# Retrieval start of a two-layer trunk: tile 0 normalized in the merge stage, first two queries split between tile 0 and the other tiles, score buffer by head

## What was changed

- In `merge`, VectorE adds only tile 0 to the residual, takes its statistics, waits for the gain and bias and normalizes it. The adds of the other tiles, their statistics and scaling move to the start of `retrieve`, ahead of the choice for unit 0; their bias add moves behind that choice.
- Queries are made in ten jobs instead of the nine of before: heads 0 and 1 for tile 0 alone, heads 2 to 7 for all tokens, then heads 0 and 1 for tiles 1 to 3. Three jobs (0, 1 and 2) run before the rows; the other seven run between the rows of units 0 to 6. The weights of jobs 8 and 9 are loaded again, so that a layer loads ten heads' weights instead of eight. Job 1 has a weight buffer of its own, in a part of the score buffer that is written later.
- The score buffer is laid out by head and side first and tile second; turned tiles go to banks 6, 7, 4, 5.

```diff
+OUT_ORDER = [(t, h) for t in range(NT) for h in range(2)]
+OUT_BANK = (6, 7, 0, 3, 1, 4, 2, 5)
...
@@ merge, VectorE
-                for n, (t, h) in enumerate(order):
-                    dve.wait_ge(o_full, n + 1)
-                    xs = x[:, t, h * 512:(h + 1) * 512]
-                    nc.vector.scalar_tensor_tensor(xs, xs, ALPHA, banks[out_bank[n]][:, :], ALU.mult,
+                for h in range(2):
+                    dve.wait_ge(o_full, h + 1)
+                    xs = x[:, 0, h * 512:(h + 1) * 512]
+                    nc.vector.scalar_tensor_tensor(xs, xs, ALPHA, banks[OUT_BANK[h]][:, :], ALU.mult,
                                                    ALU.add).then_inc(o_out, 1)
-                    if h == 1:
-                        dve.wait_ge(o_out, n + 1)
-                        stats_of(dve, x[:, t, :], stats[:, t], moments1[:, t], var_eps[:, t:t + 1], ln_done, 4 * t)
+                dve.wait_ge(o_out, 2)
+                stats_of(dve, x[:, 0, :], stats1[:, 0], moments1[:, 0], var_eps1[:, 0:1], ln_done, 0)
+                dve.wait_ge(gb_in, 16)
+                dve.wait_ge(rstd_done, 1)
+                step(nc.vector.tensor_scalar(x[:, 0, :], x[:, 0, :], moments1[:, 0, 0:1], rstd1[:, 0:1],
+                                             ALU.subtract, ALU.mult))
+                step(nc.vector.tensor_tensor(x[:, 0, :], x[:, 0, :], gb1[:, 0, :], ALU.mult))
+                step(nc.vector.tensor_tensor(x[:, 0, :], x[:, 0, :], gb1[:, 1, :], ALU.add))
@@ retrieve
-        scores = sb("scores", [P, NT, 2 * RH, NK])
+        scores = sb("scores", [P, 2 * RH, NT, NK])
+        wq_1 = scores[:, 10:16].rearrange("p s t k -> p (s t k)")[:, 0:2 * (DC + 1) * P].rearrange(
+            "p (s c k) -> p s c k", s=2, c=DC + 1)
...
+        jobs = [(0, 0, P), (1, 0, P)] + [(head, 0, T) for head in range(2, RH)] + [(0, P, T), (1, P, T)]
+        BEFORE = 3
+
+        def weights_of(job, s):
+            return wq_1[:, s] if job == 1 else wq[:, s]
+
+        def turn_bank(n):
+            return banks[(6, 7, 4, 5)[n % 4]]
@@ SyncE
-                for h in range(RH):
+                for job, (head, _, _) in enumerate(jobs):
                     for s in range(2):
-                        if h >= 1:
-
-                            sp.wait_ge(s_full[s], h + 1)
-                        sp.dma_start(wq[:, s], w_q[layer, 2 * h + s]).then_inc(w_full[s], 16)
+                        if job >= 2:
+
+                            sp.wait_ge(s_full[s], 1 if job == 2 else job)
+                        sp.dma_start(weights_of(job, s), w_q[layer, 2 * head + s]).then_inc(
+                            w1_full if job == 1 else w_full[s], 16)
@@ VectorE
+                def copies(job, s):
+                    head, a, b = jobs[job]
+                    dve.wait_ge(s_full[s], job + 1)
+                    nc.vector.tensor_copy(scores[:, 2 * head + s, a // P:b // P, :],
+                                          banks[2 + s][:, a:b].rearrange("p (t k) -> p t k", k=NK)).then_inc(s_out[s], 1)
+                    dve.wait_ge(s_out[s], job + 1)
...
-                step(scale(0))
-                step(nc.vector.tensor_tensor(x[:, 0, :], x[:, 0, :], gb1[:, 0, :], ALU.mult))
-                nc.vector.tensor_tensor(x[:, 0, :], x[:, 0, :], gb1[:, 1, :], ALU.add).then_inc(x1_ready, 1)
+                for n in range(2, 2 * NT):
+                    t, h = OUT_ORDER[n]
+                    xs = x[:, t, h * 512:(h + 1) * 512]
+                    nc.vector.scalar_tensor_tensor(xs, xs, ALPHA, banks[OUT_BANK[n]][:, :], ALU.mult,
+                                                   ALU.add).then_inc(o_out, 1)
                 for t in range(1, NT):
+                    dve.wait_ge(o_out, 2 * t + 2)
+                    stats_of(dve, x[:, t, :], stats1[:, t], moments1[:, t], var_eps1[:, t:t + 1], ln_done, 4 * t)
+                for t in range(1, NT):
+                    dve.wait_ge(rstd_done, t + 1)
                     scale(t).then_inc(scaled, 1)
+                for _ in choose(0, 0):
+                    pass
                 for t in range(1, NT):
                     dve.wait_ge(gained, t)
                     nc.vector.tensor_tensor(x[:, t, :], x[:, t, :], gb1[:, 1, :], ALU.add).then_inc(x1_ready, 1)
-                for s in range(2):
-                    dve.wait_ge(s_full[s], 1)
-                    step(nc.vector.tensor_copy(scores[:, 0, s, :], banks[2 + s][:, 0:P]))
-                    dve.sem_inc(s_out[s], 1)
-                for _ in choose(0, False):
-                    pass
-                for s in range(2):
-                    copies(0, s)
-                for _ in choose(1, True):
+                for _ in choose(1, 1):
                     pass
                 half_gates(0)
...
-                    parts = choose(unit + 2, unit + 2 < RH) if unit + 2 < UNITS else iter(())
+                    parts = choose(unit + 2, unit + 2 if unit + 2 < len(jobs) else None) if unit + 2 < UNITS else iter(())
@@ ScalarE
                 copy_turned(0)
-                for s in range(2):
-                    query(s, P)
+                for job in range(2):
+                    for s in range(2):
+                        query(job, s)
+                gates(0)
                 for t in range(1, NT):
                     copy_turned(t)
-                for _ in range(AHEAD):
-                    for s in range(2):
-                        query(s)
-                for unit in range(2):
-                    gates(unit)
+                for s in range(2):
+                    query(2, s)
+                gates(1)
@@ TensorE
                 turn(0)
                 pe.wait_ge(xT_copied, 2)
...
-                for t in range(1, NT):
-                    turn(t)
-                pe.wait_ge(xT_copied, 2 * NT)
-                for head in range(AHEAD):
+                for job in range(BEFORE):
+                    if job == 2:
+                        for t in range(1, NT):
+                            turn(t)
+                        pe.wait_ge(xT_copied, 2 * NT)
+                    if job < 2:
+
+                        pe.wait_ge(o_out, 2 * NT)
                     for s in range(2):
                         for c in range(DC):
-                            project_chunk(head, s, c)
+                            project_chunk(job, s, c)
                     for s in range(2):
-                        score(head, s)
+                        score(job, s)
...
-                        ahead = head + AHEAD if tile == 0 and head + AHEAD < RH else None
+                        ahead = head + BEFORE if tile == 0 and head + BEFORE < len(jobs) else None
```

More of the change, by code:

```diff
@@ L97, in build @@
         rstd1 = keep("rstd1", [P, NT])
+        stats1 = keep("stats1", [P, NT, 2, 6])
+        var_eps1 = keep("var_eps1", [P, NT])
         minus_half = keep("minus_half", [P, 1])
@@ L366, in build @@
                            y_hi, y_lo)
-                merge(nc, layer, layer_sem, banks, x, y_hi, y_lo, w_merge, bgate, ln1, gb1, moments1, rstd1, minus_half, stats_of,
+                merge(nc, layer, layer_sem, banks, x, y_hi, y_lo, w_merge, bgate, ln1, gb1, moments1, rstd1, stats1, var_eps1,
+                      minus_half, stats_of,
                       ring, turn_and_split, unit_products)
@@ L370, in build @@
                 xT = retrieval.enter_context(nc.sbuf_tensor(f"xT{layer}", [P, DC, T], F32))
-                retrieve(nc, layer, layer_sem, row_in, psum, banks, x, xT, gb1, moments1, rstd1, w_q, ident, alpha_ident, iota16, table_base,
+                retrieve(nc, layer, layer_sem, row_in, psum, banks, x, xT, gb1, moments1, rstd1, stats1, var_eps1, stats_of, w_q, ident, alpha_ident, iota16, table_base,
                          minus_half, uv_rows, ln2)
@@ L951, in _, with merge @@
                                             ALU.mult).then_inc(normed, 1)
-def merge(nc, layer, layer_sem, banks, x, y_hi, y_lo, w_merge, bgate, ln1, gb1, moments1, rstd1, minus_half, stats_of,
+def merge(nc, layer, layer_sem, banks, x, y_hi, y_lo, w_merge, bgate, ln1, gb1, moments1, rstd1, stats1, var_eps1,
+          minus_half, stats_of,
           ring, turn_and_split, unit_products):
@@ L981, in merge @@
         N_STEPS = 5 * DC
-        order = [(t, h) for t in range(NT) for h in range(2)]
-        out_bank = (6, 7, 0, 3, 1, 4, 2, 5)
         def split_x(c):
@@ L1029, in _ @@
                     ring.take(pe, c % 2)
-                    for n, (t, h) in enumerate(order):
+                    for n, (t, h) in enumerate(OUT_ORDER):
                         if c == 0 and n in (2, 4, 6):
@@ L1033, in _ @@
                         cols = slice(t * P, (t + 1) * P)
-                        mm = unit_products(pe, banks[out_bank[n]][:, :],
+                        mm = unit_products(pe, banks[OUT_BANK[n]][:, :],
                                            [((merged_hi[:, c, cols], merged_lo[:, c, cols]),
@@ L1106, in _, with retrieve @@
                 ring.split_all(pool, N_STEPS + DC)
```

(77 more changed lines are left out.)

10 lines of the change are left out of this document (3 added, 7 removed).

## The program it belongs to

```python
x = layer_norm(ALPHA * x + merged @ w_out, ln1_g, ln1_b)
x = layer_norm(ALPHA * x + peer_ffn(x, ...), ln2_g, ln2_b)

def peer_ffn(x, w_query, sub_keys, u_tab, v_tab):     # blocks of 128 tokens
    qh = (xb @ w_query).reshape(t, 8, 2, 128)          # 8 heads, 2 sides
    sc = einsum('thpc,hpkc->thpk', qh, sub_keys)       # 128 keys a side
    top_s, top_i = top_k(sc, 16)                       # per side
    # 16 x 16 candidates of the two sides, the best 16 of them, softmax over them
    best_s, best_j = top_k(cand_s, 16); gates = softmax(best_s)
    u, v = u_tab[experts], v_tab[experts]              # 16 rows a head and token
    h = gelu(einsum('thkd,td->thk', u, xb))
    return einsum('thk,thkd->td', gates * h, v)
```

## Where the time went without the edit

| what | value |
|---|---|
| time, median of 3 | 4176.3 us (4175.55 to 4178.52) |
| profiled execution: its time, its span | 4171.12 us, 4168.6 us |
| TensorE, VectorE, ScalarE, GpSimd busy | 84%, 61%, 20%, 40% of the span |
| indirect gathers, both layers | 1024, together 1073.81 MB |
| HBM traffic in the slices in which only gathers run | 413 to 420 GB/s |
| loads of query weights, both layers | 32 of 576 KB |
| last product of `merge`, layer 0, ends | 706.4 us |
| end of normalizing tile 0, layer 0 | 717.9 us |
| VectorE, choice of the experts of unit 0, without its score copies | 730.6 to 740.1 us |
| VectorE, dot products of four rows | 4.7 us |

### Its profile

The page is one execution under the profiler, slowest core; times in us unless marked ns, Lnnn a source line. Parts: engine busy times, 40 slices in busy tenths (PEclk is TensorE's granted clock), DMA queues, the critical chain, the costliest instruction groups (busy, mean ns, idle before and its releaser), DMA issues. The chain is left out here.

```text
span 4168.6 us, 37670 instructions
## 1 busy us (share of the span) xinstructions
PE 3512.8 (84%) x11312; PEld 1944.3 (47%) x11312; DVE 2527.4 (61%) x6612; ACT 847.2 (20%) x2379; POOL 1684.8 (40%) x1326
## 2 busy tenths in 40 slices
PE   6999998799877777778879899979988877788776
PEld 4776787344333333333348668854433333333332
DVE  3327334567777777787631653346777778777774
ACT  1235322111111111111112443211111111111111
POOL 0433444244444444444424234432444444454442
PEclk8999999999999999998889999989999899988998
DMA  8220222599999999999922112247999999999996
GB/s 204 86 85 23 84 98 82 227 399 406 420 420 420 420 413 420 413 406 420 416 96 92 62 36 96 96 180 272 405 416 420 420 420 416 417 413 417 407 420 281
DMA packets 192323, 1213.42 MB, mean 291 GB/s; under 512 B 20368, under 2 KB 26528, under 8 KB 60192
## 3 DMA queue, kind: packets, MB, share of 16 engines
q0 software_dynamic: 147456, 1073.81, 62.8%
q1 hardware_dynamic: 44704, 137.70, 10.4%
HBM read 1201.99 MB, written 9.44 MB: 291 GB/s over the span
## 5 line engine op out<-in xcount | busy, mean ns | idle before, releaser
L1213 POOL DMA_INDIRECT uv_ring<-uv_tab,idx_all x1024 | 1191.3, 1163 | 1525.7 <-PE psum L1489 1411.0
L1324 DVE CUSTOM_DVE_ANT_0 uv_ring<-uv_ring,x 128x1024 f32<-128x1024 f32 x1024 | 1233.7, 1222 | 570.0 <-DMA uv_ring<-uv_tab,idx_all 569.4
L1488 PE MATMUL psum<-uv_ring,diag 128*128 128x512 f32 x2048 | 1171.3, 656 | 473.4 <-ACT diag L1456 472.7
L1489 PE MATMUL psum<-uv_ring,diag 128*128 128x512 f32 x2048 | 1129.0, 635 | 0.0
L1488 PEld LDWEIGHTS psum<-uv_ring,diag 128*128 128x128 f32 x2048 | 402.5, 206 | 1077.1 <-ACT diag L1456 651.0
L1489 PEld LDWEIGHTS psum<-uv_ring,diag 128*128 128x128 f32 x2048 | 421.8, 206 | 552.3 <-issue 552.3
L1456 ACT ACTIVATE diag<-ident,weight 128x128 f32<-128x128 f32 x1024 | 338.8, 392 | 469.3 <-DVE weight L1341 256.8
L1448 ACT ACTIVATE th<-z_in 128x4 f32<-128x4 f32 x256 | 52.3, 204 | 1622.8 <-DVE z_in L1329 1622.5
L531 POOL TENSOR_TENSOR w_lo<-raw_mw,w_hi 128x1024 fp32r<-128x1024 f32 x96 | 229.7, 2392 | 320.0 <-POOLq L530 320.0
L1471 PE MATMUL psum<-xT,wq 128*128 128x512 f32 x512 | 251.8, 617 | 29.0 <-DMA wq<-w_q 27.5
L531 POOL TENSOR_TENSOR y_lo<-raw_w,y_hi 128x1024 fp32r<-128x1024 f32 x56 | 136.3, 2435 | 252.4 <-POOLq L530 252.4
(11 more groups left out here) (208 smaller groups left out, 3841.3 us busy)
## 6 DMA issues: line engine op xcount, KB each, us to landing
raw_mw<-w_merge SPq DMA_DIRECT2D x96, 512.0 KB, 3.4
raw_w<-w_proj SPq DMA_DIRECT2D x56, 512.0 KB, 3.4
wq<-w_q SPq DMA_DIRECT2D x32, 576.0 KB, 7.7
uv_ring<-uv_tab,idx_all POOLq DMA_INDIRECT x1024, 17.0
wm<-w_mem SPq DMA_DIRECT2D x4, 2048.0 KB, 21.0
bias_rows<-ext_sb SPq DMA_DIRECT2D x1, 5120.0 KB, 55.4
bias_odd<-bias_rows SPq DMA_DIRECT2D x2, 2048.0 KB, 8.1
bias_even<-bias_rows SPq DMA_DIRECT2D x2, 1536.0 KB, 7.0
```

What stands on the lines that cost most here:

```text
L1213: nc.gpsimd.indirect_dma_start(ring[:, slot, :], None, uv_rows, bass.IndirectOffsetOnAxis(ap=idx_all[:, unit, k:k + 1], axis=0)).then_inc( ...
L1324: done = mark(nc.vector.tensor_tensor_reduce(u, u, tokens, 1.0, 0.0, ALU.mult, ALU.add, z[:, g % 2, k:k + 1]))
L1488: pe.matmul(acc(tile, 0), d, v[:, 0:512], start=False, stop=last)
L1489: pe.matmul(acc(tile, 1), d, v[:, 512:1024], start=False, stop=last).then_inc(row_free, 1)
```

## Expected

Gathers filling the DMA engines at 420 GB/s bound each layer's retrieval, except its start. Some 42 us a layer gained, less 5.6 for reloads and 3 for start-up losses: net 33, 66 in all, so 4110 us, range 4088 to 4138.

## Measured

Faster: a run takes 2.1% less time than it did.

The changed kernel takes 4088.96 us (median of four executions, 4081.67 to 4091.59) and the kernel before 4176.22 us: a ratio of 0.9785, 95% interval 0.9773 to 0.9797. That is 87 us less by the medians and 90 us (85 to 95) by the ratio. The profiled execution took 4081.67 us (span 4079.9 us), 89.5 us less than the profiled one of before.

What follows compares the result with a forecast made beforehand.

Steps and rivals of the forecast that it cites:

- the start: First gathers of each layer's retrieval: first slot freed at about 766 us, thirteenth gather some 42 us earlier.
- start-up losses: Deduction from the gain in each layer's retrieval: perhaps 3 us a layer given back.
- a hole ahead of the thirteenth gather: Wait for the first freed slot, 54.4 us, while TensorE makes three full queries; the change almost closes it.
- the price of the reloads: Two more heads' weights, 2.36 MB a layer among gathers that fill the DMA engines: 5.6 us a layer given back.
- The early normalization: Ahead of the first choice: tile 0 turned at about 710 us instead of 718, first gather at 735 to 737.
- The way to the other side: Units with projections, seven instead of five: TensorE granted 0.83, units 52 us instead of 43, kernel 4236 us; chance of slower 0.05.

## Afterwards

### Why the prediction was right in direction and too small in size

The forecast was 4110 us, 66 us less than before, with a range of 4088 to 4138 us: 42 us a layer gained at the start of the gathers, less 5.6 us for loading two heads' weights again and 3 us of start-up losses. The kernel took 87 us less by the medians and 90 us by the ratio (interval 85 to 95), which puts it at the lower edge of that range or just below.

**The main cause, as forecast: a hole ahead of the thirteenth gather, which the split of the queries closes.** Twelve gathers fill the ring; the thirteenth had to wait until TensorE had made three full queries (14 to 16 us each, with 8.3 and 5.9 us of waiting for weights) and added a first row. In the kernel before it was issued at 809.6 us, after 54.4 us of waiting; in the changed one at 759.8 us, after 8.7 us. Sixteen gathers from the first on took 82.5 us at 239 GB/s before and 45.3 us at 384 GB/s after. From the fourteenth gather to the 81st, all are 44.4 us earlier in layer 0. In layer 1 they are 88.4 us earlier; 42.9 us of that were there already when the last product of the merge stage of layer 1 ended (2696.7 us instead of 2739.6), so this start brought another 45.5 us. With the normalization put back to its old place and only the queries split, the kernel took 4098.5 us, 79 us less than the kernel before by the medians and 82 by the ratio, and its fourteenth gather came 38.3 us earlier; so the split queries are most of it.

**Step that was a little small: the start.** The forecast had 42 us a layer. The full query was put at 742 to 758 us by a duration of 16 us read from two queries of the kernel before (15.85 and 15.99 us) at granted clocks of 0.88 and 0.87; the first full query of that kernel had taken 14.00 us at 1.00. In the changed kernel it ran from 740.2 to 754.2 us, 14.0 us, at 1.00 (2.4 GHz). The first slot was freed some 6 us sooner than forecast. A wait that the forecast had left out took most of that back: the weights of head 3 were loaded from 755.2 us on, when the scores of the query before had freed their buffer, beside gathers still under way, and TensorE waited 4.4 us for them after the first row. Net 44.4 and 45.5 us, so 6 us too small for the two layers.

**Step that was wrong: 3 us a layer of start-up losses.** The forecast took them off the gain without a row for them. Units 1 to 4 took 44.2 us each before and after, and the fourteenth gather already held all losses. There were none behind it, 6 us in the sum.

**Step that was right: the price of the reloads.** Two more heads' weights a layer were priced at 5.6 us among gathers that fill the DMA engines. Without these loads the kernel took 4078.7 us, 10.3 us less than the changed one for two layers (tiles 1 to 3 then choose by wrong weights for two heads); with eight more heads' weights a layer loaded where only gathers run it took 4134.6 us, 45.7 us more, 2.9 us a head.

**Term that was missing: where the ring begins in memory.** The change moved two small buffers to the outer scope, and with them the ring of gathered rows, from 224 to 192 bytes past a multiple of 256. The forecast had no term for it. The gathers' packets took 2604.7 us an engine instead of 2616.2, and behind unit 4 the time follows them. With nothing but a pad of 32 bytes in the kernel before, which put the ring on a multiple of 256, the packets took 2573.2 us and the kernel 4133.4 us, 43.6 us less than before. With the same pad in the changed kernel, which put the ring back to 224 bytes past a multiple, the packets took 2611.8 us and the kernel 4095.8 us: 7.1 and 6.8 us more than in the changed kernel, and the two stretches of gathers behind unit 4 took 7.3 us more. So this term is worth some 7 us here. The sum with what was measured is 44.4 + 45.5 for the starts, less 10.8 for the loads, plus 7.3 for the ring: 86.4 us, against 86.9 us by which the last gather comes earlier and 87 us by the medians. The profiled executions differ by 89.5 us; the 2.6 us between, most of them behind the last gather, have no cause shown. Of the 21 us between the forecast gain and the 87 us, this term is a third, the start and the start-up losses nearly all of the rest, 6 us each.

The Trainium skill, page "DMA: Bandwidth & Descriptors", section "How a descriptor splits into AXI transactions", says that a descriptor is cut at 256-byte boundaries and that one which starts off such a boundary fetches from the boundary below, so that bytes it does not use cost beats as well. Taken for the written side, which is this document's assumption, that gives for 8192 bytes 256 beats from an aligned address, 262 from 192 bytes past it and 263 from 224 past it, an estimate of 2.3% and 2.7% more. The traces agree in the order and not in the size: 313.0, 316.8 to 317.2 and 317.7 to 318.2 ns, which is 1.2 to 1.3% and 1.5 to 1.7% more. The pads move all buffers of the retrieval together. That it is the ring's address and not that of another buffer is argued from the packets, which write to the ring alone, and was not tried by itself; nor is the split into beats shown by any run.

**The early normalization, the other part of the forecast start, is no gain alone.** Tile 0 was turned at 709.6 us instead of 718.0, as forecast, and the first gather came at 733.3 us, 2 to 4 us before the 735 to 737 us of the forecast. But with the queries left whole and the normalization early, the kernel took 4180.5 us, ratio 1.0005 (0.9995 to 1.0015): the choice for unit 0 now stands ahead of the bias adds of the other tiles, TensorE waited 13.1 us for them, and the fourteenth gather came 7.0 us later than before. (Its ring has moved as in the changed kernel, which pays for part of that delay.) Beside the split queries the early normalization brings about 6 us in layer 0 (44.4 against 38.3 us).

**The way to the other side did not come.** The forecast's strongest rival had the granted clock of TensorE fall to 0.83 in the units with projections, where it is busy nearly all the time, and the kernel take 4236 us. The granted clock was 1.00 (2.4 GHz) in all of units 1 to 6 in both layers, with TensorE busy 42.0 of the 42.9 us of unit 5.

### What to carry to other kernels

In a pipeline whose ring is fed by full DMA engines, look for the event that frees the first slot, not for the first transfer: bringing the first gather forward by 5.6 us was worth nothing while the first freed slot came later. Work that only later tiles need can go behind the first rows even at the price of loading its weights twice, here 5.6 us against 38 us a layer. And when a change moves buffers, compare the mean time of one packet before and after: 1% of it is 26 us here, and in the kernel before a pad of 32 bytes alone made half the gain of the whole change.

### What the runs showed of the hardware that was not expected

The time of a gather's packet went with where the buffers of the retrieval, the ring that it writes to among them, begin in a partition: a mean of 313.0 ns for 8 KB at a multiple of 256 bytes, 316.8 to 317.2 ns at 192 past it and 317.7 to 318.2 ns at 224 past it, or 427 against 420 GB/s in the slices with gathers alone. From 1200 to 1900 us the DMA share reads 1.01 at each of the three places, with 424, 417 and 416 GB/s, so the share does not show it; the rate and the packets do.
